# Ten modulation slabs moved from TensorE matmuls to VectorE row sums, with gates through a scratch row in DRAM

**Profile.** The page is one execution under the profiler, slowest core; times in us unless marked ns, Lnnn a source line. Parts: engine busy times, 40 slices in busy tenths (PEclk is TensorE's granted clock), DMA queues, the critical chain, the costliest instruction groups (busy, mean ns, idle before and its releaser), DMA issues.

```text
span 1708.4 us, 21683 instructions; the slowest of 8 cores (1701.2 to 1708.4 us)
## 1 busy us (share of the span) xinstructions
PE 1584.6 (93%) x8013; PEld 749.1 (44%) x8142; DVE 548.6 (32%) x942; ACT 347.1 (20%) x687; POOL 285.6 (17%) x257
## 2 busy tenths in 40 slices
PE   2588889889999999999999999999999999999997
PEld 2233444444444444444444444444444444444443
DVE  2356741793355522243110220110220011220047
ACT  3410760564323211132001001000001100000124
POOL 2000000000000003331000351000450000540048
PEclk9999889999999999999999999999999999999998
DMA  9999596767889795944987354442455342455434
GB/s 232 188 168 169 180 170 102 114 100 130 125 136 149 127 231 114 145 87 86 145 139 124 60 88 86 88 72 52 74 99 95 54 87 38 73 103 94 71 90 161
DMA packets 50343, 198.54 MB, mean 116 GB/s; under 512 B 2240, under 2 KB 2496, under 8 KB 46784
## 3 DMA queue, kind: packets, MB, share of 16 engines
q0 software_dynamic: 43760, 159.78, 56.1%
q1 hardware_dynamic: 6480, 37.35, 6.4%
HBM read 348.52 MB, written 8.39 MB: 209 GB/s over the span
## 4 chain that ended last, share of the span: by engine, by line
PE 79%; DMA 10%; DVE 4%; issue 3%; POOL 2%; ACT 1%; POOLq 0%; DVEq 0%; ACTq 0%; SPq 0%
PE psf L418 55%; PE psf L694 14%; DMA slab<-w_kv 5%; PE psf L575 2%; POOL xres L1371 2%; DMA slab<-w_mod 2%; DMA xt<-xs 2%; DMA slab<-w_out 2%; PE psf L664 1%; PE psf L427 1%; DVE kf L1100 1%; PE psf L684 1%; PE psf L412 1%; DVE sp_u L1085 0%; DVE h2T L1186 0%
## 5 line engine op out<-in xcount | busy, mean ns | idle before, releaser
L418 PE MATMUL psf<-h2T,slab 128*128 128x512 bf16 x2634 | 579.0, 379 | 2.8
L418 PEld LDWEIGHTS psf<-h2T,slab 128*128 128x128 bf16 x2688 | 262.7, 98 | 319.3 <-issue 4.0
L1371 POOL TENSOR_TENSOR xres<-xres,etmp 128x512 f32<-128x512 f32 x160 | 218.3, 1369 | 236.3 <-DVE etmp L1208 226.3
L694 PE MATMUL psf<-slab,hT 128*128 128x512 bf16 x1128 | 247.9, 379 | 1.3
L418 PE MATMUL psf<-hxT,slab 128*128 128x512 bf16 x1024 | 225.3, 379 | 0.0
L1340 DVE TENSOR_TENSOR hT<-psf,sgate 128x512 bf16<-128x512 f32 x88 | 60.8, 691 | 481.6 <-PE psf L418 481.6
L938 ACT ACTIVATE sgate<-psf 128x512 bf16<-128x512 f32 x88 | 52.5, 597 | 779.9 <-PE psf L418 761.2
L1208 DVE TENSOR_TENSOR etmp<-psf,bc 128x512 f32<-128x512 f32 x160 | 110.6, 691 | 278.6 <-PE psf L694 175.9
L694 PEld LDWEIGHTS psf<-slab,hT 128*128 128x128 bf16 x1152 | 112.7, 98 | 135.9
L418 PEld LDWEIGHTS psf<-hxT,slab 128*128 128x128 bf16 x1024 | 99.3, 98 | 119.0 <-issue 4.1
L418 PE MATMUL psf<-slab,hxT 128*128 128x512 bf16 x496 | 116.3, 387 | 1.1 <-issue 0.3
(11 more groups left out here) (195 smaller groups left out, 1046.7 us busy)
## 6 DMA issues: line engine op xcount, KB each, us to landing
slab<-w_mod POOLq DMA_DIRECT2D x24, 2048.0 KB, 18.0
slab<-w_ffn_gate POOLq DMA_DIRECT2D x11, 2048.0 KB, 15.7
slab<-w_ffn_up POOLq DMA_DIRECT2D x11, 2048.0 KB, 15.2
slab<-w_ffn_down POOLq DMA_DIRECT2D x12, 1536.0 KB, 12.1
xt<-xs SPq DMA_DIRECT2D x16, 1024.0 KB, 11.1
slab<-w_in POOLq DMA_DIRECT2D x6, 2048.0 KB, 28.6
slab<-w_conv POOLq DMA_DIRECT2D x8, 1536.0 KB, 23.4
xres<-xs SPq DMA_DIRECT2D x8, 1024.0 KB, 12.7
```

The costliest lines, as they stand in the source:

```text
L418: ins = pe.matmul(ps, lhsT=lhs(k), rhs=rhs(k), start=(k == 0), stop=(k == KC - 1))
L694: ins = pe.matmul(ps[:], lhsT=hT[:, c, t * 128:(t + 1) * 128], rhs=slab[:, c, :], start=(c == 0), stop=(c == nk - 1))
L1371: pool.tensor_tensor(out=x, in0=x, in1=added_in(added[0])[:], op=ALU.add).then_inc(G.sem, G.tick("res", added[0]))
```

**Starting point.**

| | us |
|---|---|
| median of 3 runs | 1709.56 |
| profiled execution, its own time | 1709.92 |
| its span (slowest core) | 1708.4 |
| PE busy | 1584.6 (93%) |
| VectorE busy | 548.6 (32%) |
| ScalarE busy | 347.1 (20%) |
| GpSimd busy | 285.6 (17%) |

**Task.**

```python
mx = silu(c) @ w_mod + b_mod
sh1, sc1, gt1, sh2, sc2, gt2 = split(mx, 6)          # slabs 0-3, 4-7, 8-11, 12-15, 16-19, 20-23
hx = rmsnorm(x, norm1_g) * (1 + sc1) + sh1
q, k, v, g, lf, lb, cb, cc, cx = split_proj(hx @ w_in)
...                                                  # gated linear attention and gated convolution
x = x + gt1 * (concat(o, y_conv) @ w_out)
h2 = rmsnorm(x, norm2_g) * (1 + sc2) + sh2
x = x + gt2 * ((silu(h2 @ w_ffn_gate) * (h2 @ w_ffn_up)) @ w_ffn_down)
return rmsnorm(x, final_g)
```

**Patch.** Ten slabs (8 to 11, 14, 15, 20 to 23) are laid out transposed in DRAM as four blocks of 128 columns x 2,048, one output column to a partition. They become jobs of the kind `fold`, which TensorE skips. VectorE multiplies each block by a copy of silu(c) on all partitions and sums along the row (`accum_out`); four such instructions make one slab. ScalarE makes that copy from `c`, broadcast by DMA, once for slabs 8 to 15 and once for 20 to 23. GpSimd waits for VectorE, not for TensorE, before it loads over such a slab. The folded gates go out to a scratch row in DRAM and come back broadcast, on SyncE's queue. The reload of x (tiles 0 to 5) is issued ahead of the last gt1 gate's round trip. The slabs also stand in other places of the job order.

```diff
     for ch in range(8):
         jobs.append(("conv", ch, t["w_conv"][ch], KC, 384))
-        if ch < 4:
-            mod(8 + ch)
+        if ch % 2 == 0:
+            fold(8 + ch // 2)
     for n in range(4):
         jobs.append(("outproj", n, t["w_out"][n], KC, 512))
-        if n < 2:
-            mod(14 + n)
+        if n % 2 == 0:
+            fold(14 + n // 2)
     gt2 = [20, 21, 22, 23]
     for pi, (c0, nch) in enumerate(PIECES):
         for s in range(nch // 4):
             jobs.append(("gate", (pi, s), t["w_ffn_gate"][c0 // 4 + s], KC, 512))
-            if gt2:
-                mod(gt2.pop(0))
+            if pi == 0 and s > 0:
+                fold(gt2.pop(0))
             jobs.append(("up", (pi, s), t["w_ffn_up"][c0 // 4 + s], KC, 512))
-            if gt2:
-                mod(gt2.pop(0))
+            if pi == 0 and s < 2:
+                fold(gt2.pop(0))
...
             steps.append(("group", j))
+            if n % 2 == 1 and j < 4:
+                steps.append(("fold", j))
...
             for i, (kind, n, _, nk, cols) in enumerate(JOBS):
+                if kind == "fold":
+                    continue
...
+            def silu_row(v):
+                act.wait_ge(c_in, 16 * (v + 1))
+                act.activation(out=silu_c[v][:], in_=c_row[v][:], func=AF.Silu).then_inc(A.sem, A.tick("silu_c", v))
...
+            def fold(n, b):
+                i = MOD_AT[n]
+                slab, landed = slab_of(i)
+                acc = stat[:, 24 + 4 * (n % 2):28 + 4 * (n % 2)]
+                if b == 0:
+                    dve.wait_ge(*landed)
+                    dve.wait_ge(A.sem, A.at("silu_c", n // 20))
+                dve.scalar_tensor_tensor(out=slab[:, b, :], in0=slab[:, b, :], scalar=1.0, in1=silu_c[n // 20][:],
+                                         op0=ALU.mult, op1=ALU.mult, accum_out=acc[:, b:b + 1]).then_inc(V.sem, V.tick())
+                if b == 3:
+                    V.known[("job", i)] = V.n
+                    dve.wait_ge(V.sem, V.n)
+                    out = bmT[:, n, :] if n // 4 in (2, 5) else modT[:, VI[n // 4], n % 4 * 4:n % 4 * 4 + 4, 0]
+                    dve.tensor_tensor(out=out, in0=acc, in1=bmT[:, n, :], op=ALU.add).then_inc(V.sem, V.tick("folded", n))
...
                 elif kind == "outproj":
+                    if n % 2 == 1:
+                        for b in range(4):
+                            fold(14 + n // 2, b)
...
-                elif kind == "gate":
-                    late(i)
+                elif kind == "gate" and n in ((0, 1), (0, 2)):
+                    for b in range(4):
+                        fold(18 + 2 * n[1], b)
                 elif kind == "up":
-                    late(i)
+                    if n in ((0, 1), (0, 2)):
+                        for b in range(4):
+                            fold(19 + 2 * n[1], b)
...
                     if turn > 1:
-                        pool.wait_ge(P.sem, P.at("job", user[b, turn - 1]))
+                        j = user[b, turn - 1]
+                        line = V if JOBS[j][0] == "fold" else P
+                        pool.wait_ge(line.sem, line.at("job", j))
...
+            def load_gates(n0, qs):
+                for q in qs:
+                    v, count = n0 // 20, 16 * (n0 // 20 * 4 + q + 1)
+                    sp.wait_ge(V.sem, V.at("folded", n0 + q))
+                    sp.dma_start(out=gate_d[v, q].rearrange("(p b) -> p b", b=4), in_=bmT[:, n0 + q, :]).then_inc(gate_out, 16)
+                    sp.wait_ge(gate_out, count)
+                    if v == 0 and q == 0:
+                        sp.wait_ge(A.sem, A.at("silu_c", 0))
+                    sp.dma_start(out=bc[:, q * 512:(q + 1) * 512], in_=gate_d[v, q].partition_broadcast(128)).then_inc(gate_in, 16)
...
                 if kind == "outproj" and n == 0:
+                    load_gates(8, range(3))
                     sp.wait_ge(P.sem, P.at("f", NT - 1, "og"))
                     for t in range(NT):
                         if t == 6:
+                            load_gates(8, (3,))
                             sp.wait_ge(P.sem, P.at("conv", 7, 5))
                         sp.dma_start(out=xres[t][:], in_=xs[t]).then_inc(xres_in[t // 6], 16)
```

More of the change, by code:

```diff
@@ L65 @@
 COLS = 1536
-PACK = 5 * 128 + 128 + 128 + 96 + 8 + 4 + 2 + 1
+PACK = 5 * 128 + 128 + 96 + 8 + 4 + 2 + 1
+FOLDED = [8, 9, 10, 11, 14, 15, 20, 21, 22, 23]
+MATMULS = [n for n in range(24) if n not in FOLDED]
 NEAR = [3, 4, 2, 5, 1, 6, 0, 7]
@@ L86, in mod, with fold @@
     def mod(n):
-        jobs.append(("mod", n, t["w_mod"][n], KC, 512))
+        jobs.append(("mod", n, t["w_mod"][MATMULS.index(n)], KC, 512))
+    def fold(n):
+        jobs.append(("fold", n, t["w_fold"][FOLDED.index(n)], 4, D))
     for q in range(4):
@@ L202, in program @@
     pack_d = din("pack", [128, PACK])
-    dram = {"w_mod": din("w_mod", [24, 4, 128, 4 * 512])}
-    bmod = din("b_mod", [6, D])
+    dram = {"w_mod": din("w_mod", [len(MATMULS), 4, 128, 4 * 512]), "w_fold": din("w_fold", [len(FOLDED), 4, 128, D])}
+    c_d = din("c_row", [D])
     dram["w_in"] = din("w_in", [6, 4, 128, 4 * 512])
@@ L218, in program @@
     out_d = nc.dram_tensor("out", [NT, 128, D], F32, kind="ExternalOutput").ap()
+    gate_d = nc.dram_tensor("gate_rows", [2, 4, 512], F32).ap()
     JOBS = jobs_table(dram)
-    MOD_AT = {n: i for i, (kind, n, *_) in enumerate(JOBS) if kind == "mod"}
+    MOD_AT = {n: i for i, (kind, n, *_) in enumerate(JOBS) if kind in ("mod", "fold")}
     LATE = late_mods(JOBS)
@@ L242, in program @@
     consts = pack[:, 0:640].rearrange("p (a i) -> p a i", a=5)
[L243 to L246, removed]
+    rows = pack[:, 640:768]
+    bmT = pack[:, 768:864].rearrange("p (n j) -> p n j", j=4)
+    mask, flags, pick = pack[:, 864:872], pack[:, 872:876], pack[:, 876:878]
+    bias_row = pack[:, 878:879]
     identb = alloc("identb", [128, 128], BF16)
@@ L267, in program @@
     assert cur[0] - wga_off >= 16384
+    silu_c = [alloc("silu_c0", [128, D], BF16, off=wga_off)]
     ones = alloc("ones", [128, 128], F32)
@@ L314, in program @@
     etmp += [palloc(f"etmp{2 + i}", [128, 512], F32, R1 + i * 2048) for i in range(4)]
+    c_row = [bc, palloc("c_row1", [128, D], F32, R1)]
+    silu_c.append(palloc("silu_c1", [128, D], BF16, R1))
     scaled = palloc("scaled", [128, D], F32, 32768)
@@ L388, in program @@
         xres_in = [stack.enter_context(nc.semaphore(f"xres_in{i}")) for i in range(2)]
-        gate_bias_in = stack.enter_context(nc.semaphore("gate_bias_in"))
+        c_in, gate_out, gate_in = (stack.enter_context(nc.semaphore(n)) for n in ("c_in", "gate_out", "gate_in"))
         slab_in = [stack.enter_context(nc.semaphore(f"slab_in{i}")) for i in range(NSLAB + 1)]
@@ L433, in mod_columns @@
                 pe.wait_ge(V.sem, V.at("mrow", n))
[L434 to L439, removed]
+                for j in range(4):
+                    ins = pe.matmul(psx[:, 2 * j:2 * j + 2], lhsT=mrow[:, j * 128:(j + 1) * 128], rhs=pick, start=True, stop=True)
+                ins.then_inc(P.sem, P.tick("modx", n))
             def late(i):
@@ L900, in _ @@
                     if n == 0:
+                        act.wait_ge(P.sem, P.at("u", *UNITS[-1], "gate"))
+                        silu_row(0)
                         forward_state(0)
@@ L921, in _ @@
                             part_rstd(("ft", t), t, 36)
+                            if t == 6:
+                                act.wait_ge(V.sem, V.at("job", MOD_AT[15]))
                             if t >= 2:
                                 columns(("ft", t - 2), t - 2)
+                elif kind == "up" and n == (0, 0):
+                    silu_row(1)
                 elif kind == "last" and n == 1:
@@ L1023, in mod_columns @@
                 dve.wait_ge(P.sem, P.at("modx", n))
[L1024 to L1030, removed]
-                B.give(V, "modx", n)
+                dve.tensor_tensor(out=modT[:, VI[v], q4 * 4:(q4 + 1) * 4, :], in0=B.of("modx", n)[:, 0:8].rearrange("p (j t) -> p j t", t=2),
+                                  in1=bmT[:, n, :].unsqueeze(2).to_broadcast([128, 4, 2]), op=ALU.add).then_inc(V.sem, V.tick("modT", n))
+                B.give(V, "modx", n)
+            def fold(n, b):
[12 more added lines that the diff above has]
+                    dve.tensor_tensor(out=out, in0=acc, in1=bmT[:, n, :], op=ALU.add).then_inc(V.sem, V.tick("folded", n))
             def late(i):
@@ L1203, in residual @@
                 dve.wait_ge(P.sem, P.at(*key))
-                dve.wait_ge(V.sem, gate)
+                dve.wait_ge(gate_in, 16 * gate)
                 back = 2 if i < 130 else 6
@@ L1295, in _ @@
                                 late(i)
+                        elif what == "fold":
+                            fold(8 + n // 2, at)
                         elif what == "forward":
@@ L1305, in _ @@
                     for t in range(NT):
-                        residual((kind, n, t), V.at("bc", 8 + n), n)
```

(36 more changed lines are left out.)

**Forecast.** The prediction took TensorE to set the time where the change acts, with VectorE's added work mostly hidden. Its sum was 1709.6 - 21.3 + 6 + 2 = 1696 us, with a range of 1686 to 1708 us.

**After the run.** Change in run time: +4.2%.

The kernel after takes 1782.1 us (median of four runs, 1769.0 to 1787.4) against 1709.3 us before: 1.042 times the time, 95% interval 1.035 to 1.049, so 4% slower. Run again in a later session, unchanged, it took 1758.7 us (median of five runs), 1.029 times the time of the kernel before beside it (1.025 to 1.033). The two intervals don't meet. Throughout, runs in which one half of the chip took over 1% longer than the other at a lower clock are left out of ratios.

A forecast was written before the change was run, and what follows sets the result against it.

The forecast's parts named there:

- the whole delay of loads: Feed-forward up and gate jobs: slabs held longer by VectorE delay loads, but DMA time is tight but enough; 2 us added.
- the eight PSUM banks: Convolution jobs and output projection 1: the eight banks should absorb VectorE's added passes, so no time was added.
- 0.77 x 33 = 25 us of DMA: Feed-forward jobs: two slabs cost about 25 us of DMA against the 27.6 us of an up or gate job.
- the prediction's fear, VectorE holding the ring: Slab loads: slabs held longer by VectorE delay later loads; 2 us added.
- The fold ahead of the last output projection: Output projection 3: slab 15's fold precedes the first residual and delays the first normalised tile; TensorE waits some 6 us.
- The saving: TensorE: ten products, eight gate spreads, two turns into columns (18.3 us) and 3.0 us of waits go: 21.3 us, all on the path.
- The strongest way to the other side: Convolution and early feed-forward jobs: folds hold the ring, later slabs land 3 to 5 us late, eight times; about 1725 us; no separate chance.

**Why the prediction was wrong.**

**The main cause** is that TensorE ran out of slabs. It waited 22 to 26 us once for the last convolution slab, up to 16 us for two up slabs and 2 to 8 us for an output projection's slab, where before it waited for none of them by more than 1.7 us. The prediction put the whole delay of loads at 2 us: two slabs, it said, are "tight but enough, so I add 2 us". That is the step that failed. On a core with a steady clock the term measured 22.8 + 12.5 + 3 = 38 us.

**In the convolution jobs** the prediction asked only whether the eight PSUM banks would absorb VectorE's passes. They did: TensorE waited at most 2 us for VectorE there. For the loads it put nothing; its count of slabs against an average DMA share was made for the feed-forward jobs. What set the wait was when the loads could go out. A folded slab takes a place in a ring of three until VectorE is done with it, and it stood between the last two convolutions. The last convolution's load therefore went out one job ahead of its use. Slab 11 waited for VectorE to finish slab 10, and the 6 MB reload of x stood behind the same slab's gate. So the DMA engines were busy 0.43 of the 22 us ahead of 608 us and 0.99 of the 45 us behind, where the kernel before spread the same loads at 0.83 and 0.84, and the slab took 44.8 us to land. With the slabs left on TensorE and only their order changed the wait was 5.5 to 8.2 us and the kernel took 1718.6 us against 1707.9. With x sent some 10 us sooner the 24 to 26 us became 17 to 21. With the four gt1 slabs put back on TensorE, in their old places, the wait was gone and the kernel took 1725 to 1726 us in two runs of three, where the kernel after took 1749 to 1750 in its two fastest (the kernel before took 1708 us beside either). What is left of the 25 us, some 12, is put down to slab 11's late issue; that was not run alone and so is argued, not shown. The Trainium skill, page "DMA: Bandwidth & Descriptors", section "Queues, rings and completion order", has each DMA engine go round between the queues that have work. This trace agrees as far as it shows: the weight slab on GpSimd's queue and the tiles on SyncE's were in flight together, and both were slow (44.8 us, and 34 us as the median tile).

**In the first feed-forward jobs** the prediction put two slabs at 0.77 x 33 = 25 us of DMA against a job of 27.6 us. The 33 us is a reading that doesn't hold: in that stretch of the kernel before pairs of slabs were issued every 29.6 us (805.83, 835.39 and 864.96 us on core 0). And a mean share leaves out that the engines stand idle between pairs. The pair itself took 28.8 us from its first issue to its second landing (the second slab landed 27.8 us after its own issue, the median of two), more than one job, and this was just hidden: the second slab was issued at 806.82 us and first used at 835.83, 29.0 us later, as a job then also held a gate's spread and a slab's product. After, the pair took 33.2 us with six slabs folded and 33.5 us with all ten, and with six folded TensorE needed the second slab 27 us after the first issue: a wait of 6.4 us. The waits for the two up slabs came to 6 to 16 us on the cores with a steady clock there; in the first run, six cores that multiplied at 0.81 waited 3.2 us or less, since the slower job hid the transfer. Freeing the folded slab some 7 us sooner left the transfer at 35 us and the waits at 5 to 16 us, 3 us less on average. So the prediction's fear, VectorE holding the ring, is worth little there. Of the shorter time to hide the transfer 1.8 us is what was taken off TensorE; why the pair itself took over 4 us longer stays open.

**The fold ahead of the last output projection** was predicted to make TensorE wait 6 us for the first normalised tile. The waits for normalised tiles went from 4.8 to 12.1 us, 7.3 more. The mechanism was right and the size near.

**The saving** was put at 21.3 us: ten products, eight spreads of a gate, two turns into columns and 3.0 us of waits. It is seen where it can be read alone. From the issue of the first convolution slab's load to the end of the seventh convolution core 0 took 205.6 us before (419.82 to 625.42) and 194.3 us after (412.68 to 606.99, in the later session), 11.3 us less; four products, four spreads and the 3.0 us make 10.4. In a core with a steady clock, waits of 46 us more, 8 to 9 us of half clock at four restarts and 21.3 us less give +33 us, and that core spanned 1736 us against 1701 to 1706 before.

**The clock** was no step of the prediction at all. The kernel after took 1749 to 1768 us in one session and 1769 to 1787 us in the other, and the profiled run of either had the long wait, 22 to 26 us. In the profiled run of the slower session every core ran at a granted clock of 0.81 for some 155 us, which costs 29 us less the 12 to 16 us of up-slab waits that it hides on six of them, and the two slowest cores had a second such stretch ahead of the change. In another run of that session, not traced, cores 0 and 5 spanned only 1720 us while cores 2 and 3 took 1779 and 1775. What sets this off is open, and it isn't shown that the change does. One idle stretch of 13 to 15 us put into the kernel before didn't do it, the kernel after with idles of 22 to 26 us did it on no core behind 600 us in the later session, and six folded slabs did it on two cores of eight. With nothing folded two cores had it ahead of the inserted idle. The Trainium skill, page "TensorE: Matmul & The Clock Gate", section "Seeing it yourself", has a peak-current limiter that takes a whole die to 13/16 of the clock once three of its cores run dense matmuls and holds it while the load lasts. 13/16 is the 0.81 seen, so the level agrees. In the traced runs the rest doesn't: the 0.81 came to pairs of cores, each with its own start, and ended after some 155 us under the same load, and all eight cores multiplied at 1.00 for most of the span. Two runs that were not traced look more like that rule: one of the kernel before, 1988 us, with a mean clock of 0.82 on cores 0 to 3 and 0.97 to 0.98 on the others, and one with x sent sooner, 1981 us, with 0.81 to 0.83 on cores 4 to 7.

**The strongest way to the other side** named the right mechanism, folds that hold the ring, at 1725 us, but as eight delays of 3 to 5 us. It was one of 22 to 26 us and three smaller ones.

**What to carry to other kernels.**

Moving work off the bound engine pays in full only if its operands' buffers come free no later than before: write down, for each load, which buffer frees it and what else is issued within the same few microseconds. An average DMA share says nothing of that; look for a stretch where the engines would sit half idle ahead of one where they are full. A transfer that "just fits" behind a job stops fitting when the job gets shorter.

**What the runs showed of the hardware.**

- A third level of TensorE's granted clock, 0.81, for about 155 us at a time, on pairs of cores (6 and 7 at 150 to 305 us in one run, 4 and 5 at 785 to 940 us in another), with the same program in some executions and not in others; 590 recorded matmuls against 732 in 155 us.
- On the core whose restarts were read, the matmuls behind waits for a slab of 22.8, 4.4 and 6 us began at a granted clock of 0.50, and each restart cost about 2 us on top: 16 matmuls in 5.95 us instead of 3.45.
- A multiply with row sum over 128 x 2,048 bf16 elements takes VectorE 2.28 us (median of forty), and the reading of the accumulator behind it 0.08 us more.
